# Sharing the residual update behind a norm between VectorE, GpSimd and ScalarE

**Trace summary.** One profiled execution on the slowest core, in us unless ns is written; L12 is line 12 of the kernel. 1 busy time (PEld: TensorE's weight loads), 2 busy tenths in 40 slices (PEclk: granted clock), 3 DMA queues, 4 the chain that ended last, 5 costly groups with the idle time before them and its releaser, 6 DMA issues. The chain is left out here.

```text
span 1676.7 us, 29598 instructions
## 1 busy us (share of the span) xinstructions
PE 1614.9 (96%) x12462; PEld 1519.3 (91%) x12462; DVE 717.7 (43%) x1095; ACT 557.5 (33%) x942; POOL 252.8 (15%) x331
## 2 busy tenths in 40 slices
PE   7999989999999997989999989999999999999988
PEld 6999989999999996989999869898898989989978
DVE  3467645443244434555765440423314133242455
ACT  5232544222132324342236341322314133131352
POOL 6653301000000002117521120000000000002010
PEclk9999999999999999999999969999999999999999
DMA  5348541232232321313462427787787877879212
GB/s 175 89 120 158 157 156 64 92 106 98 71 98 89 112 78 51 120 62 94 129 158 87 160 102 222 257 259 283 225 296 243 278 280 229 290 234 358 83 52 89
DMA packets 74216, 264.24 MB, mean 158 GB/s; under 512 B 10281, under 2 KB 10801, under 8 KB 74081
## 3 DMA queue, kind: packets, MB, share of 16 engines
q1 hardware_dynamic: 59760, 219.51, 40.5%
q0 software_dynamic: 14336, 43.02, 8.7%
HBM read 241.38 MB, written 21.34 MB: 157 GB/s over the span
## 5 line engine op out<-in xcount | busy, mean ns | idle before, releaser
L756 PE MATMUL lin<-h_hi,whi 128*128 128x260 f32 x1616 | 430.9, 288 | 23.6 <-DVE h_lo L1824 23.4
L756 PE MATMUL lin<-h_lo,whi 128*128 128x260 f32 x1616 | 422.9, 283 | 0.0
L756 PEld LDWEIGHTS lin<-h_hi,whi 128*128 128x128 f32 x1616 | 306.8, 190 | 34.0 <-issue 28.1
L756 PE MATMUL lin<-h_hi,wlo 128*128 128x260 f32 x1616 | 327.0, 284 | 0.0
L756 PEld LDWEIGHTS lin<-h_lo,whi 128*128 128x128 f32 x1616 | 306.5, 190 | 0.3
L756 PE MATMUL lin<-zreg,wreg 128*128 128x160 f32 x2048 | 284.5, 301 | 1.7 <-issue 1.7
L756 PEld LDWEIGHTS lin<-zreg,wreg 128*128 128x128 f32 x2048 | 280.9, 191 | 4.8 <-issue 4.7
L756 PEld LDWEIGHTS lin<-h_hi,wlo 128*128 128x128 f32 x1616 | 250.4, 190 | 0.0
L1821 DVE TENSOR_TENSOR wlo<-wreg,whi 128x1024 fp32r<-128x1024 f32 (+1 forms) x140 | 183.7, 1314 | 81.4 <-ACT whi L1305 78.8
L1305 ACT ACTIVATE whi<-wreg 128x1024 fp32r<-128x1024 f32 (+1 forms) x140 | 151.4, 1088 | 65.5 <-DMA wreg<-in_ffn_w_down 26.9
L1821 DVE TENSOR_TENSOR region_b<-zreg,lin 128x160 f32<-128x160 f32 x88 | 28.2, 321 | 319.6 <-PE lin L756 319.6
(11 more groups left out here) (351 smaller groups left out, 2440.5 us busy)
## 6 DMA issues: line engine op xcount, KB each, us to landing
wreg<-in_moe_w_gate SPq DMA_DIRECT2D x64, 512.0 KB, 5.1
wreg<-in_moe_w_up SPq DMA_DIRECT2D x64, 512.0 KB, 5.9
wreg<-in_moe_w_down SPq DMA_DIRECT2D x56, 512.0 KB, 4.4
wreg<-in_w_in_slabs SPq DMA_DIRECT2D x44, 512.0 KB, 4.4
ring_more<-in_moe_w_gate SPq DMA_DIRECT2D x24, 512.0 KB, 4.7
ring_more<-in_moe_w_up SPq DMA_DIRECT2D x24, 512.0 KB, 4.5
wreg<-in_ffn_w_gate SPq DMA_DIRECT2D x22, 512.0 KB, 3.5
wreg<-in_ffn_w_up SPq DMA_DIRECT2D x22, 512.0 KB, 3.5
```

The costliest lines, as they stand in the source:

```text
L756: return nc.tensor.matmul(out, lhsT, rhs, start=start, stop=stop)
```

**Timings so far.**

| | before |
|---|---|
| median of 3 runs | 1679.69 us |
| the profiled execution's own time | 1678.52 us |
| its span | 1676.7 us |
| mean granted TensorE clock | 0.979 |
| TensorE (PE) busy | 1614.9 us (96%) |
| VectorE (DVE) busy | 717.7 us (43%) |
| ScalarE (ACT) busy | 557.5 us (33%) |
| GpSimd (POOL) busy | 252.8 us (15%) |
| chain that ended last, on PE | 39% of the span |

**Computes.**

```python
h = _rms_norm(x, W['norm_mix_pre'][i])
mix, ... = _mixer(h, i, W, ...)
x = x + _rms_norm(mix, W['norm_mix_post'][i])
h = _rms_norm(x, W['norm_ffn_pre'][i])
f = _swiglu(h, ...) if i % 2 == 0 else _moe(h, ...)
x = x + _rms_norm(f, W['norm_ffn_post'][i])
gate = jax.nn.sigmoid(_rms_norm(x, W['norm_ple'][i]) @ W['ple_w_gate'][i])
x = x + gate * (p[i] @ W['ple_w_proj'][i])

def _rms_norm(x, w):
    return x * rsqrt(mean(x * x, axis=-1) + RMS_EPS) * w
```

**Patch.** GpSimd takes chunks 2, 5 and 7 whole: it multiplies `acc` by `rn` in place and adds the product to `x`. Their norm weight is put on before by ScalarE: where it copies `acc` out of PSUM (N = 0 and 2), as that copy's scale, and behind the square of the chunk (N = 1 and 3), as one more copy in place. VectorE scales and adds chunks 0, 1, 3, 4 and 6, each add right behind its scaling, with the lower halves (or the sums of squares) of all chunks between them. The waits on chunks are renumbered.

```diff
+        BY_POOL, BY_DVE = (2, 5, 7), (0, 1, 3, 4, 6)
...
+        def x_added(eng, N, c):
+            if c in BY_POOL:
+                eng.wait_ge(x_pool, N * len(BY_POOL) + BY_POOL.index(c) + 1)
+            else:
+                eng.wait_ge(x_dve, N * len(BY_DVE) + BY_DVE.index(c) + 1)
...
             def add_x(N):
-                for c in range(1, DC, 2):
-                    pool.wait_ge(ut_ready, N * DC + c + 1)
-                    pool.tensor_tensor(x[:, c], x[:, c], ut[:, 1], ALU.add).then_inc(x_pool, 1)
+                pool.wait_ge(r_ready, 5 * (N // 2) + 2 + 2 * (N % 2))
+                for c in BY_POOL:
+                    pool.tensor_tensor(acc[:, c], acc[:, c], rn, ALU.mult)
+                    pool.drain()
+                    pool.tensor_tensor(x[:, c], x[:, c], acc[:, c], ALU.add).then_inc(x_pool, 1)
...
+                def weighted(d):
+                    if d in BY_POOL:
+                        cp(acc[:, d], acc[:, d], scale=cols[:, 48 + 8 * L + d:49 + 8 * L + d])
...
-                    cp(two(acc[:, n]), lin[:, 2 * s:2 * s + 2, 0:HALF]).then_inc(pair_free[s], 1)
+                    w = {"scale": cols[:, 16 + 8 * L + n:17 + 8 * L + n]} if n in BY_POOL else {}
+                    cp(two(acc[:, n]), lin[:, 2 * s:2 * s + 2, 0:HALF], **w).then_inc(pair_free[s], 1)
...
             def normed(N, w, h=None, sums=None):
-                for c in range(DC + 2):
-                    if h is not None and c >= 2:
-                        low_h(*h, c - 2)
-                    if c < DC:
-                        if N or c >= 2:
-                            dve.wait_ge((x_dve, x_pool)[c % 2], N * DC // 2 + c // 2)
-                        stt(ut[:, c % 2], acc[:, c], cols[:, w + c:w + c + 1], rn, ALU.mult, ALU.mult).then_inc(ut_ready, 1)
-                    if c % 2 and c < DC:
-                        dve.wait_ge(ut_ready, N * DC + c)
-                        tt(x[:, c - 1], x[:, c - 1], ut[:, 0], ALU.add).then_inc(x_dve, 1)
+                def scaled(c):
+                    j = BY_DVE.index(c)
+                    if N or j >= 2:
+                        dve.wait_ge(x_dve, N * len(BY_DVE) + j - 1)
+                    stt(ut[:, j % 2], acc[:, c], cols[:, w + c:w + c + 1], rn, ALU.mult, ALU.mult).then_inc(ut_ready, 1)
+                def to_x(c):
+                    j = BY_DVE.index(c)
+                    dve.wait_ge(ut_ready, N * len(BY_DVE) + j + 1)
+                    tt(x[:, c], x[:, c], ut[:, j % 2], ALU.add).then_inc(x_dve, 1)
+                def rest(c):
+                    if h is not None:
+                        low_h(*h, c)
                     if sums is not None:
-                        add_squares(sums, c - 2)
+                        add_squares(sums, c)
+                scaled(0)
+                to_x(0)
+                scaled(1)
+                rest(0)
+                to_x(1)
+                scaled(3)
+                rest(1)
+                to_x(3)
+                scaled(4)
+                rest(2)
+                to_x(4)
+                rest(3)
+                scaled(6)
+                rest(4)
+                to_x(6)
+                for c in range(5, DC):
+                    rest(c)
```

More of the change, by code:

```diff
@@ L1018, in _ @@
                     for c in range(DC):
-                        pe.wait_ge((x_dve, x_pool)[c % 2], DC * L + c // 2 + 1)
+                        x_added(pe, 2 * L, c)
                         for a in range(2):
@@ L1386, in wait @@
                 def wait(c):
-                    act.wait_ge((x_dve, x_pool)[c % 2], N * DC // 2 + c // 2 + 1)
+                    x_added(act, N, c)
                 return wait
@@ L1611, in square_acc7 @@
                         square(5 * L + 3, d, two(acc[:, d]))
+                        weighted(d)
                     def first_slots_act(k):
@@ L1778, in square_acc @@
                             square(5 * L + 3, 2 * i + s, two(acc[:, 2 * i + s]))
+                            weighted(2 * i + s)
                         if e == 0:
```

**Outcome.** New time over old: 1.0072, so slower.

| | before | after |
|---|---|---|
| median time | 1679.91 us (4 runs) | 1690.77 us (4 runs, 1689.7 to 1691.59) |
| the profiled execution's own time | 1678.52 us | 1691.17 us |
| its span | 1676.7 us | 1689.4 us |
| mean granted TensorE clock | 0.979 | 0.975 |
| DVE busy, instructions | 717.7 us, 1095 | 730.2 us, 1087 |

The ratio of after to before is 1.0072, 95% interval 1.0055 to 1.0089: slower by 10.9 us by the medians. VectorE has eight instructions fewer and is busy 12.5 us longer.

What follows compares the result with a forecast made beforehand. TensorE, busy 96%, was taken as the bound, with gains only in four stretches waiting for the residual add: 0.7, 1.0, 2.2 and 3.5 us, 7.4 us off 1679.7, giving 1672.3 us, between 1669 and 1677.5.

Steps and rivals of the forecast that it cites:

- What bounds the kernel there: Whole span: TensorE is busy 96%, so only four stretches where it waits for the residual add can give time back.
- VectorE has two operations fewer per stretch, 1.4 us: Each stretch: five scalings and five adds on VectorE replace eight and four, saving about 1.4 us.
- GpSimd needs two operations of 1.69 us per chunk, ahead of the need: Each stretch: GpSimd finishes its three chunks in some 10.5 us, before they are needed.
- The rival, GpSimd slowing VectorE: Each stretch: 0.18 us on 20 VectorE operations, 3.6 us, cancels the gain; about 1683 us in all; slower given 0.04.
- First stretch, 0.7 us gained from an earlier first chunk: Behind the first norm: TensorE waits once, until 250.08 us, so only the earlier first chunk counts, 0.7 us.
- the step about chunk 1: Second stretch: chunk 1 arrives 0.7 us later, within a net gain of 1.0 us there.
- The wait for chunk 6: Second stretch: ScalarE's wait of 1.58 us for chunk 6 goes, chunk 7 drawn along; net gain there 1.0 us.
- Third and fourth stretch, 2.2 and 3.5 us gained: Third: TensorE's waits for chunks 6 and 7, 2.2 us; fourth: waits of 1.62 and 0.97 us go, 3.5 us.
- the half-speed matmuls: Fourth stretch, 1621.7 to 1628.3 us: part of these matmuls, which follow waits, goes, within the 3.5 us gain.
- ScalarE's extra weightings fall into idle time: Behind the second norms: ScalarE's three extra weightings fit its idle time.
- The 0.8 us waits: Each stretch: VectorE's waits for ScalarE's rounding of a late chunk mostly close, as each add follows its scaling at once.

**Why the prediction was wrong.**

The forecast was 1672.3 us, 7.4 us faster; measured were 1690.77 us against 1679.91, 10.9 us slower. **The main cause: VectorE and GpSimd do not run side by side on these operations, they take turns.** A VectorE operation of 128x520 on two SBUF inputs takes about 0.75 us; beside GpSimd's products and adds it took 1.77 to 1.89 us in the first stretch of the changed kernel, six times, and 1.66 to 1.92 us six times in each of the others. The step of the forecast that failed is the price of GpSimd's work on VectorE: its sum put it at nothing. With GpSimd's operations cut to 8 of 520 columns, and the rest of the change in place, all VectorE operations on `x` were back under 0.77 us, the granted clock of the first stretch was 0.85 as before the change, and the kernel took 1668.53 us. With all the work on VectorE it took 1675.34 us, and dead GpSimd products beside that made it 1694.98 us.

Point by point:

- *What bounds the kernel there: right.* TensorE waits for VectorE's chunks in four stretches, and nearly all of the loss arose in them: 5.4, 2.9, 1.6 and 2.5 us of the 12.7 us between the two profiled executions.
- *"VectorE has two operations fewer per stretch, 1.4 us": right in count, wrong in what it bought.* It was busy 20.80 us of the first 22.60, where it had been busy 16.54 of 22.8. The sum gave GpSimd's six operations a price of zero on VectorE. They cost it about six times 1.0 us in the first stretch, over four times the 1.4 us that it was spared, and lengthened six of its operations in each other stretch too.
- *"GpSimd needs two operations of 1.69 us per chunk, ahead of the need": the chunks did come in time for the most part.* The 1.69 us of the kernel before was already a number with a turn in it: in the changed kernel GpSimd's first product took 1.27 us, VectorE's first scaling beside it 1.89, and six products in a row, alone, took 7.46 us. In the fourth stretch it was GpSimd that lost: its first add came 4.09 us after the product, while VectorE's operations ran at 0.69 to 0.76 us, and ScalarE then waited 0.96 us for it. That these 4.09 us were a wait for a turn is read from the durations and was not tested:

```profile
1623.47 1.36 POOL L570 TENSOR_TENSOR x<-x,zreg 128x520 f32<-128x520 f32 x1 [4.09 <-issue]
```

- *The rival, GpSimd slowing VectorE: the right mechanism, with two wrong numbers.* It was priced at 0.18 us on each of some 20 operations, 3.6 us per stretch, from the largest lower half of 937 ns against a median of 759; measured were 1.0 us on each of the six operations that met GpSimd, about 6 us in the first stretch. Its sum was not carried through either: 3.6 us in four stretches against a gain of 7.4 us is about 1687 us and not 1683, and that this lies near the measured 1690.77 us is luck, since the number of operations was too large and the price of one too small. The row of 937 ns was a bad witness. In the kernel before GpSimd's adds ran mostly while VectorE waited 0.8 us for ScalarE, so they met it only at the edge. The price stood in the third stretch, where sums of squares ran into GpSimd's adds. These are rows of the kernel before: the addition to a sum of squares that met a GpSimd add, the same addition for the next chunk without a meeting, and the GpSimd add of the first:

```profile
957.43 1.77 DVE L1821 TENSOR_TENSOR zreg<-zreg 128x520 f32<-128x520 f32 x1
959.80 0.68 DVE L1821 TENSOR_TENSOR zreg<-zreg 128x520 f32<-128x520 f32 x1
...
956.97 1.68 POOL L559 TENSOR_TENSOR x<-x,zreg 128x520 f32<-128x520 f32 x1 [1.31 <-DVE zreg L1824]
```

- *First stretch, 0.7 us gained from an earlier first chunk: where the missing price did most.* The scaling of chunk 0 and its lower half each lost a turn, TensorE began 2.5 us later (252.60 us against 250.08, with the stretch starting 0.2 us later), and waited 2.10 us more for the second chunk. Behind the longer waits it also ran at the lower of its two clock levels for longer: pairs of 128x260 matmuls took 0.64 us instead of 0.40 until 262.75 us, where before it was so until 255.9. The mean granted clock of the stretch fell from 0.85 to 0.70. So 5.4 us were lost where VectorE itself ended only 2.4 us later relative to its start. The clock was a consequence: with GpSimd's operations cut to 8 columns it was 0.85 again. There, the first chunk's wait was 4.9 us against 5.45 before the change, so about 0.5 us of the 0.7 of this step are there as long as nothing meets GpSimd.
- *Second stretch: the step about chunk 1 was right in kind.* It comes late by its new place. Expected were 0.7 us, but each of VectorE's first six operations was stretched to 1.7 us or more as well, and TensorE waited 4.03 us for chunk 0 and 2.34 for chunk 1. ScalarE rounded the last chunk 5.7 us later after the start of the stretch than before (30.07 us against 24.37). The wait for chunk 6 went, as forecast. Only 2.9 of the 5.7 us were left at the end of the stretch: in the profile of the kernel before, TensorE took the last chunks at the lower clock level (0.66 us for eight matmuls of 128x130), in that after the change at the higher one (0.43 us).
- *Third and fourth stretch, 2.2 and 3.5 us gained: lost by the same turns, 1.6 and 2.5 us.* The late waits did go, but waits of 1.57 and 1.34 us (third) and 3.38 and 1.15 us (fourth) came up earlier on. In the third stretch VectorE already had four long operations before the change. In the fourth the half-speed matmuls, part of which was to go, lasted from 1628.84 to 1638.8 us, where they had lasted from 1621.7 to 1628.6. The 0.8 us that the profiles lose between the third stretch and the fourth are not explained by the change: with all the work on VectorE the time from the start of one to the start of the other was 657.25 us, as after the change (657.23).
- *ScalarE's extra weightings fall into idle time: right.* With all work on VectorE, the kernel took 1675.56 us with them and 1675.34 us without.
- *Order: worth something, but not what was forecast.* The 0.8 us waits were to close because an add follows its scaling at once. They closed in the old order too, to 0.19 and 0.27 us, once VectorE did GpSimd's adds in them; the new order left one wait of 0.21 us in the first stretch. VectorE doing everything took 1675.34 us in the new order (1670.93 to 1677.61) and 1678.22 us in the old one (1673.28 to 1681.06), so the gain of 2.9 us by the medians is less sure than the turns are.

What is behind the turns is stated by the Trainium skill, "SBUF — State Buffer", section "Who interferes with whom": a VectorE instruction with two SBUF inputs contends with a GpSimd instruction that reads SBUF, and not with one that only writes. The runs agree on both sides: GpSimd's reading products held VectorE up (1.54 us an operation instead of 0.62 in a kernel of nothing else), while 18 memsets per stretch left the time at 1674.61 us. The same section says that an instruction with at most one SBUF input, outside the two-port modes, does not contend. With its second input in PSUM, VectorE's six operations took 3.73 us alone and 3.73 us beside GpSimd. How much is lost depends on GpSimd's operation too: beside its one-input form, which also reads SBUF, VectorE's operations took 0.77 us.

One thing is left open: how far the whole change would gain if `rn` or `acc` were read from PSUM, so that fewer of VectorE's operations met GpSimd. It was not tried. With GpSimd's work left out almost wholly, 1668.53 us were reached, but that kernel leaves out most of the residual update of three chunks.

**What to carry to other kernels.**

Work moved from VectorE to GpSimd is not free to VectorE while both read two inputs from SBUF: price each GpSimd product or add at about 1 us of VectorE per 520 columns (here more than the 0.7 us of doing it there), unless VectorE is idle then, or takes one input from PSUM. To see it in a trace before trying, do not look at medians, or at operations that begin as the other engine ends: find one that begins while most of a GpSimd operation is still to run, and compare it with its like. And when an engine's help falls into waits of the engine that it helps, the help may be worth nothing: VectorE did GpSimd's four adds per stretch in its own waits, and the kernel took 1678.22 us against 1679.96 before, timed together.

**What was not expected of the hardware.**

- Two-input operations of VectorE on 128x520 took 1.54 us beside GpSimd, and 0.62 alone; a `tensor_scalar` of the same size suffered more, from 0.42 us (2.49 for six) to 1.27 (7.64 for six).
- GpSimd's writes alone did not disturb VectorE at all: 17 memsets in 10.95 us, VectorE at 0.69 to 0.76 us.
- The pair is not fully serial. Six products of each took 10.24 us together, against 3.75 and 7.46 us alone (11.21 in sum). Beside GpSimd's one-input form, VectorE's six took 4.59 us within GpSimd's 11.02, whose sum alone is 3.75 and 9.38 (13.13).
